# Eight more experts cast on the way into the weight ring, and a new split of the softmax sums

### What is the reference?

```python
def _gqa_attend(q, k, v, scale):          # layers 0 and 3: 2048 latent tokens, 2304 keys
    s = jnp.einsum('bhgqd,bhkd->bhgqk', q, k).astype(jnp.float32) * scale
    p = jax.nn.softmax(s, axis=-1).astype(v.dtype)
    return jnp.einsum('bhgqk,bhkd->bhgqd', p, v)
...
for i in range(DEPTH):
    h_lat = xl * (1.0 + sc1) + sh1        # the same for the context tokens
    o_lat, o_ctx = mixer(h_lat, h_ctx, ...)
    xl = layer_norm(DEEPNORM_ALPHA * xl + g1 * o_lat, ln_gain[i, 0], ln_bias[i, 0])
    h = concatenate(xc * (1.0 + csc2) + csh2, xl * (1.0 + sc2) + sh2)
    # top-1 of 4 groups, top-2 of its 8 experts, each expert 1024 -> 512 -> 1024
    y = sum over chosen experts of weight * ((silu(h @ w_gate) * (h @ w_up)) @ w_down)
    xl = layer_norm(DEEPNORM_ALPHA * xl + g2 * y_lat, ln_gain[i, 1], ln_bias[i, 1])
```

### What does the change do?

Experts whose slot is 2 or 5 (8 of them a layer, beside the 6 first ones) are no longer copied to DRAM; `wdirect` casts them from the float32 weights into their slot, on GpSimd's queue. The routing table tells each load whether it is its turn. Copies are no longer issued in the combine and output stages. In dense attention the sums of groups 0, 3 and 6 go through TensorE with a matrix of ones into the sum's PSUM bank, VectorE adds the other six, and the product that ends a call is issued three groups after the logarithm and exponential before it. `hB` has four buffers instead of two.

```diff
+DIRECT = (2, 5)
...
-    hB = [alloc("hB%d" % i, [128, 8, 128], BF16, W0 + 80 * KB + 2 * KB * i) for i in range(2)]
+    hB = [alloc("hB%d" % i, [128, 8, 128], BF16, W0 + o * KB) for i, o in enumerate((80, 82, 60, 62))]
...
         for ex in range(NSLOT, 32):
-            for q in range(3):
+            for q in range(0 if ex % NSLOT in DIRECT else 3):
                 cvq.append((i_, wc[i_][ex][:, q * 4096:(q + 1) * 4096], wsrc_of(i_)[q][ex], "wc_%d_%d" % (i_, ex)))
...
-            if t >= 4 and (i == 0 or t % 2 == 0):
-                conv_some(i, 1)
...
+                    elif z_on and gi % 3 == 0:
+                        for s_ in range(2):
+                            P.pe(lambda e, s_=s_: e.matmul(ps[zbank][:, 0:n], lhsT=ones_bf[:], rhs=pt[:, s_, 0:n],
+                                                           start=(gi == 0 and s_ == 0), stop=(G == 1 and s_ == 1)),
+                                 r=[pn[s_], "ones_bf"], w=[PS[zbank]])
...
                     if gi == min(3, G + 1):
                         run_pend()
+                    if gi == min(6, G + 1):
+                        run_late()
...
-                                P.dve(lambda e: e.tensor_tensor(out=qT[:, h, t0:t0 + n], in0=ps[ob][:, 0:n], in1=rz[:, 0:n], op=ALU.mult),
-                                      r=[PS[ob], rzn], w=[qn])
+                                return lambda: P.dve(lambda e: e.tensor_tensor(out=qT[:, h, t0:t0 + n], in0=ps[ob][:, 0:n], in1=rz[:, 0:n], op=ALU.mult),
+                                                     r=[PS[ob], rzn], w=[qn])
...
         def p3_a(t):
-            conv_some(i, 1)
...
+        def wdirect(j):
+            def go(q):
+                def f(e):
...
+                    ve, vf, vs = preg["dv"]
+                    src = wsrc_of(li)[q][bass.ds(ve, 1)].rearrange("o p n -> (o p) n")
+                    ins = e.dma_start(out=wbuf[:, bass.ds(vs + q * 4096, 4096)], in_=src, cond=vf)
...
+            for q in range(3):
+                P.dma("pool", go(q), r=["btab"], w=["Wd%d_%d" % (j, q)] + (["Bp%d" % (j - NSLOT)] if q == 0 else []), bg=True, ring="wldp")
...
+            P.cur = None
+            if 1 <= j and j - 1 + NSLOT < NB:
+                wdirect(j - 1 + NSLOT)
```

More of the change, by code:

```diff
@@ L925, in z_fin @@
                 def z_fin():
-                    if kind == 0:
+                    if kind == 0 and G > 1:
                         P.dve(lambda e: e.tensor_tensor(out=za[:, 0, 0:n], in0=za[:, 0, 0:n], in1=za[:, 1, 0:n], op=ALU.add), r=[zan], w=[zan])
-                        P.pe(lambda e: e.matmul(ps[zbank][:, 0:n], lhsT=ones_f[:], rhs=za[:, 0, 0:n], start=True, stop=True),
+                        P.pe(lambda e: e.matmul(ps[zbank][:, 0:n], lhsT=ones_f[:], rhs=za[:, 0, 0:n], start=False, stop=True),
                              r=[zan, "ones_f"], w=[PS[zbank]])
@@ L945, in layer, with run_late @@
             zcnt = [0]
+            late = []
             def run_pend():
+                run_late()
                 for zf, fn in pend:
                     zf()
-                    fn()
+                    x = fn()
+                    if x is not None:
+                        late.append(x)
                 pend.clear()
+            def run_late():
+                for x in late:
+                    x()
+                late.clear()
             ptc = [0]
@@ L1131, in p3_h @@
                   r=["hrow1", "hF%d" % k], w=["hF%d" % k])
[L1132 to L1135, removed]
+            P.act(lambda e: e.activation(out=hB[t % 4][:], in_=hF[k][:].rearrange("p (k c) -> p c k", c=8), func=AF.Identity),
+                  r=["hF%d" % k], w=["hB%d" % (t % 4)])
+            P.dma("sp", lambda e: e.dma_start(out=hd_[t * 128:(t + 1) * 128, :], in_=hB[t % 4][:].rearrange("p c k -> p (c k)")),
+                  r=["hB%d" % (t % 4)], w=["hd_%d" % t])
         def p3_r(t):
@@ L1298, in route @@
         dv(lambda e: e.tensor_scalar(out=tab[:, 2:3], in0=tab[:, 2:3], scalar1=float(WSLOT), scalar2=None, op0=ALU.mult), w=["tab"])
-        dv(lambda e: e.tensor_copy(out=tab[:, 3:4], in_=cend[:, 31:32]), w=["tab"])
+        for k in range(2):
+            dv(lambda e, k=k: e.tensor_scalar(out=tab[:, 20 + k:21 + k], in0=tab[:, 2:3], scalar1=float(DIRECT[k] * WSLOT), scalar2=None, op0=ALU.is_equal))
+        tt(tab[:, 20:21], tab[:, 20:21], tab[:, 21:22], ALU.add)
+        tt(tab[:, 20:21], tab[:, 20:21], tab[:, 1:2], ALU.mult)
+        tt(tab[:, 1:2], tab[:, 1:2], tab[:, 20:21], ALU.subtract, w=["tab"])
+        dv(lambda e: e.tensor_scalar(out=tab[:, 22:23], in0=aux[:, 256:257], scalar1=0.0, scalar2=None, op0=ALU.is_equal), r=["aux"])
+        tt(tab[:, 22:23], tab[:, 22:23], cend[:, 31:32], ALU.mult)
+        tt(tab[:, 3:4], tab[:, 22:23], tab[:, 20:21], ALU.add, w=["tab"])
         for k in range(4):
@@ L1354, in go @@
                 return ins
-            P.dma("sp", go, r=["btab"] + [z for ex in range(NSLOT, min(32, j + 1)) for z in cvn["wc_%d_%d" % (li, ex)]], w=["Wt%d" % j, "Bk%d" % (j - NSLOT)], bg=True, ring="wld")
+            P.dma("sp", go, r=["btab"] + [z for ex in range(NSLOT, min(32, j + 1)) if ex % NSLOT not in DIRECT for z in cvn["wc_%d_%d" % (li, ex)]], w=["Wt%d" % j, "Bk%d" % (j - NSLOT)], bg=True, ring="wld")
+        def wdirect(j):
+            def go(q):
+                def f(e):
+                    if q == 0:
+                        if "d" not in preg:
+                            preg["d"] = [e.alloc_register("wd%d_%d" % (z, li)) for z in range(3)]
+                        for z, col in enumerate((0, 3, 2)):
+                            e.reg_load(preg["d"][z], btab[0:1, j, col:col + 1])
+                        preg["dv"] = (e.snap(preg["d"][0], min_val=0, max_val=31), e.snap(preg["d"][1], min_val=0, max_val=1),
+                                      e.snap(preg["d"][2], min_val=0, max_val=(NSLOT - 1) * WSLOT))
+                    ve, vf, vs = preg["dv"]
+                    src = wsrc_of(li)[q][bass.ds(ve, 1)].rearrange("o p n -> (o p) n")
+                    ins = e.dma_start(out=wbuf[:, bass.ds(vs + q * 4096, 4096)], in_=src, cond=vf)
+                    drop(e, vs, q * 4096)
+                    if q == 2:
+                        x = src.offset
+                        lo = ve * (D * 512)
+                        free_vals(e, [lo] + ([x] if i_of[0] else []) + [x * vf, x * vf + vf, x * vf + vf + -1, (x * vf + vf + -1) * 4, ve, vf, vs])
+                    return ins
+                return f
+            for q in range(3):
+                P.dma("pool", go(q), r=["btab"], w=["Wd%d_%d" % (j, q)] + (["Bp%d" % (j - NSLOT)] if q == 0 else []), bg=True, ring="wldp")
         def stA(j):
@@ L1369, in stB @@
             x = j % 2
-            deps = ["Ws%d_%d" % (ex, q) for ex in range(min(j + 1, NSLOT)) for q in range(3)] + (["Wt%d" % j] if j >= NSLOT else [])
+            deps = ["Ws%d_%d" % (ex, q) for ex in range(min(j + 1, NSLOT)) for q in range(3)] + (["Wt%d" % j] + ["Wd%d_%d" % (j, q) for q in range(3)] if j >= NSLOT else [])
             for q in range(2):
@@ L1385, in f @@
                         return dmm(e, pb[:], xT[x][:, c, :], v, q * 4096 + c * 512, c == 0, c == 7)
-                    P.pe(f, r=["xT%d" % x, "btab", "Bk%d" % j] + deps, w=[pn])
+                    P.pe(f, r=["xT%d" % x, "btab", "Bk%d" % j, "Bp%d" % j] + deps, w=[pn])
             P.act(lambda e: e.activation(out=sil[x][:], in_=ps[x][:], func=AF.Silu), r=[PS[x]], w=["sil%d" % x])
@@ L1407, in f @@
                         return dmm(e, pb[:], hidT[x][:, c, :], v, 8192 + c * 1024 + half * 512, c == 0, c == 3)
-                    P.pe(f, r=["hidT%d" % x, "Bk%d" % j], w=[pn])
+                    P.pe(f, r=["hidT%d" % x, "Bk%d" % j, "Bp%d" % j], w=[pn])
             if P.cur is None:
```

### What does the profiler show before the change?

The page is one execution under the profiler, slowest core; times in us unless marked ns, Lnnn a source line. Parts: engine busy times, 40 slices in busy tenths (PEclk is TensorE's granted clock), DMA queues, the critical chain, the costliest instruction groups (busy, mean ns, idle before and its releaser), DMA issues.

```text
span 8260.3 us, 114278 instructions; the slowest of 8 cores (8069.9 to 8260.3 us)
## 1 busy us (share of the span) xinstructions
PE 5186.5 (63%) x22098; PEld 1978.6 (24%) x22098; DVE 3312.6 (40%) x4379; ACT 3031.4 (37%) x4306; POOL 949.8 (11%) x1041
## 2 busy tenths in 40 slices
PE   2766755696536645687447868856696156665880
PEld 0222223232112213232112222213232122232320
DVE  0266655222433335222441121235322647674236
ACT  0166632121226522121225855752121456642211
POOL 0011000110120100100112122110110110000001
PEclk9899976798777866899679989976798589986995
DMA  9897967796977987894878958867785750036955
GB/s 160 251 160 91 113 108 153 185 294 198 275 135 97 122 125 161 192 305 177 255 158 105 124 78 111 120 105 179 212 275 202 203 104 5 11 106 160 308 210 172
DMA packets 353696, 1343.48 MB, mean 163 GB/s; under 512 B 115776, under 2 KB 118080, under 8 KB 289088
## 3 DMA queue, kind: packets, MB, share of 16 engines
q0 software_dynamic: 112368, 554.35, 44.2%
q1 hardware_dynamic: 240592, 780.69, 29.0%
HBM read 1781.82 MB, written 562.76 MB: 284 GB/s over the span
## 4 chain that ended last, share of the span: by engine, by line
PE 43%; DMA 14%; DVE 13%; ACT 10%; issue 9%; another core or an unknown queue 5%; SPq 3%; PEldq 2%; POOL 0%; DVEq 0%; ACTq 0%; PEld 0%; POOLq 0%
PE psall L1332 16%; PE psall L906 6%; PE psall L885 4%; PE psall L761 4%; ACT Ball L892 3%; DVE zacc L918 3%; DMA h_scr<-hB 3%; DMA y_scr<-yo 2%; PE psall L457 2%; PE psall L911 2%; DMA xg<-h_scr,lst 2%; DMA hrow<-md_scr 2%; PE psall L856 1%; DMA wm<-w_mod 1%
## 5 line engine op out<-in xcount | busy, mean ns | idle before, releaser
L892 ACT ACTIVATE Ball<-psall 128x1024 bf16<-128x1024 f32 (+3 forms) x1432 | 1333.6, 960 | 335.4 <-PE psall L885 194.5
L1332 PE MATMUL psall<-wbuf,xT 128*128 x3248 | 1039.4, 385 | 91.4 <-issue 39.8
L906 PE MATMUL psall<-Ball,Vb 128*128 128x512 bf16 (+3 forms) x2864 | 873.2, 393 | 102.2 <-ACT Ball L892 89.2
L885 PE MATMUL psall<-qT,kT 64*128 64x512 bf16 (+4 forms) x2864 | 672.0, 391 | 351.8 <-ACT Ball L892 350.3
L1388 DVE TENSOR_TENSOR hid<-sil,psall 128x512 bf16<-128x512 f32 x203 | 215.6, 1062 | 1094.9 <-PE psall L1332 1011.7
L918 DVE TENSOR_TENSOR zacc<-zacc,Ball 128x1024 f32<-128x1024 f32 x512 | 626.6, 1224 | 50.9 <-ACT Ball L892 4.1
L457 PE MATMUL psall<-wm,sT 128*2 128x512 f32 x768 | 371.9, 642 | 404.3 <-DMA wm<-w_mod 348.1
L1332 PE MATMUL psall<-wbuf,hidT 128*128 x1624 | 538.1, 391 | 115.9 <-DVE hidT L1398 56.8
L761 PE MATMUL psall<-hT,wring 128*128 128x512 bf16 (+1 forms) x1920 | 446.2, 380 | 211.3 <-DMA wring<-wq_scr 178.7
L1332 PEld LDWEIGHTS psall<-wbuf,xT 128*128 128x128 bf16 x3248 | 315.0, 97 | 785.4 <-issue 771.5
L1093 PE MATMUL psall<-w_o,qT 128*128 128x512 bf16 x1120 | 369.1, 499 | 200.5 <-DVE S L1098 192.3
(11 more groups left out here) (202 smaller groups left out, 6569.9 us busy)
## 6 DMA issues: line engine op xcount, KB each, us to landing
wbuf<-wc_scr SPq DMA_DIRECT2D x179, 3072.0 KB
wc_scr<-moe_w_gate POOLq DMA_DIRECT2D x104, 1024.0 KB, 32.0
wc_scr<-moe_w_up POOLq DMA_DIRECT2D x104, 1024.0 KB, 32.1
wc_scr<-moe_w_down POOLq DMA_DIRECT2D x104, 1024.0 KB, 33.0
y_scr<-yo SPq DMA_DIRECT2D x203, 512.0 KB
wm<-w_mod SPq DMA_DIRECT2D x48, 2048.0 KB
xs_scr<-xr SPq DMA_DIRECT2D x70, 512.0 KB
cx<-xs_scr SPq DMA_DIRECT2D x70, 512.0 KB
```

The lines of the kernel that those rows point to most:

```text
L885: P.pe(lambda e, s_=s_, lhs=lhs, rhs=rhs: e.matmul(ps[b0 + s_][:, c0:c1], lhsT=lhs, rhs=rhs[:, c0:c1], start=True, stop=True), r=names, w= ...
L892: P.act(lambda e: e.activation(out=pt[:, :, c0:c1], in_=src[:, :, c0:c1], func=AF.Exp, scale=scale), r=bn, w=pn)
L906: P.pe(lambda e, s_=s_, lhs=lhs, ob=ob, first=first, last_=last_: e.matmul(ps[obanks[ob]][:, c0:c1], lhsT=lhs, rhs=pt[:, s_, c0:c1], start ...
L1332: ins = e.matmul(out_ap, lhsT=lhsT, rhs=wbuf[:, bass.ds(v + k, 512)], start=start, stop=stop)
```

### What were the times without the change?

| what | value |
|---|---|
| median of 3 runs | 8305.19 us (8302.63 to 8389.39) |
| the profiled execution | 8261.92 us, span of its slowest core 8260.3 us |
| spans of the 8 cores | 8069.9 to 8260.3 us |
| busy share PE, DVE, ACT, POOL | 63%, 40%, 37%, 11% |
| DMA queue of the casts, gathers and copies (q0) | 44.2% of 16 engines' span |
| DMA queue of SyncE (q1) | 29.0% |
| exponentials, ACT 128x1024, mean | 960 ns |
| chain that ended last: PE, DMA, DVE, ACT, issue | 43%, 14%, 13%, 10%, 9% |

### What was predicted before the run?

It took stores and loads under 84 to 88% busy DMA to bound the output stages of layers 0 to 2, and VectorE dense attention. 8305 - 270 - 40 - 140 + 100 = 7955 us, range 7780 to 8170.

### Did it help?

Faster: a run takes 4.6% less time than it did.

The kernel takes 7955.09 us, the median of 3 runs (7919.84 to 7968.37), against 8305.19 us. The ratio is 0.9538, 95% interval 0.9436 to 0.9641. The profiled execution has a span of 7918.2 us on its slowest core, core 1 (before: 8260.3 us on core 5).

The account below looks back on a forecast made before the run.

Parts of the forecast that it names:

- Copies out of the output stage: Output stages of layers 0 to 2: removing copies, with two more hB buffers, returns 270 of 333 us.
- Dense attention: Dense attention calls: VectorE loses three adds and a wait, 14.5 us falls to 12 to 12.5, some 140 us over 64 calls.
- The start: Opening of the kernel: no term; only 40 us gained in the combine stages and at each expert stage's first gather.
- The expert stage: Expert stages: direct experts lift DMA to about 90%, some come late, GpSimd issues more; 25 us lost a layer, 100 in all.
- direct weights that come late: Expert stages, strongest way to slower: each direct expert 20 us late holds TensorE, 640 us lost, 8495 us; slower 0.06.

### Why the forecast of the time was right, and two of its terms were not

The forecast was 7955 us, and 7955.09 was measured. Part of that is luck: against the 310 us that it forecast for the output and combine stages these and the start gave 521, attention gave 24 us more than forecast, and it put a loss of 359 us at 100. So 235 us of gain and 259 us of loss were missing from it, and they nearly cancel.

- **Copies out of the output stage: right.** Forecast: 270 of 333 us come back, judged by layer 3, which had run without copies in 230 us. Measured: 295 us, mean of the cores. That the stage is this short once the copies are gone is borne out by layer 3, which had none before, got only the two further buffers for the stored activations, and took 263.9 us before and 265.9 after. The other layers got both parts, so it is not shown that the buffers would have saved nothing with the copies left in. The stage went from 84 to 88% DMA busy to 62 to 64%.

- **Dense attention: right, slightly low.** Forecast: VectorE fills a call of 14.5 us, three adds and one wait of 2.8 us leave it, ACT then bounds it at 12 to 12.5 us, 140 us in all. Measured: 164 us (5 us of loss in layer 1 taken off), of which layer 3, with 32 calls, gave 73.7, 2.3 us a call. In the profile VectorE's wait before the last product fell from 30.4 us in eleven calls to 0.0 in twelve, and VectorE now waits for the exponentials. Layer 0 fell by 94.7 us with as many copies beside its attention as before (55), and layers 1 and 2, with the same copies and an unchanged body, did not move.

- **The start: left out.** The forecast counted 40 us for all combine stages and the first gathers together, and nothing for the opening of the kernel. Measured: the three combine stages gave 92 us and the stage before the first projection fell from 387.2 to 252.9 us. Nothing had held GpSimd back there: it began copying 3.86 us into the run, SyncE stood 65 and 71 us in two issues, and TensorE's first modulation product waited 159.3 us for its weights. With the first copy at 275.4 us that wait is 16.8 us. The step that failed was to look for copies only in stages whose rows had been read.

- **The expert stage: right in sign, wrong in size and in mechanism.** Forecast: 100 us lost, from direct weights that come late, and DMA at about 90%. Measured: 359 us lost, the largest single movement of any column, and DMA at 84% in layer 0. TensorE names no late weights among its longest waits. It waited for token gathers: behind the first gather of each stage 326.5 us in 27 waits on the core read, whose expert stages grew by 377 us, and 290 us in the mean of the cores, where it had been 0 to 17. Two things make a gather late. It goes through the queue that now carries the casts: one issued behind a direct expert's three transfers landed after 35.1 us where the one before it had taken 6.3, and another after 53.5. And it is issued later: GpSimd first waits for a block to be done before it casts into the slot, and the gather stands behind that in its program, so it follows 12.5 us behind the freeing of its buffer instead of 0.8, and its lead fell from 34 us to 23 on the core read. The weights have five blocks' time, the gathers do not. The step that failed charged the direct load with its cost on the DMA engines (20 us for 3 MB, from a mean over the whole run) and its own lead, and left out what stands behind it, in the queue and in GpSimd's program. A second part was not foreseen at all: copies of attention weights that the output stage no longer issues now go out in the first blocks of the expert stage of layers 0 and 1, and two gathers behind them cost 84 of the 326.5 us (73 in the mean of the cores). The Trainium skill, page "DMA: Bandwidth & Descriptors", section "Two DMAs through the same engine are not ordered", has the rule that fits: within one queue of one DMA engine, descriptors start in order. The trace agrees: the casts' 384 packets start from 3124.9 us on, and the first packet of the gather issued behind them starts at 3152.9.

- **The remainder.** The gather waits leave some 50 of the 377 us on that core. The same 3168 gate and up products were busy for 1047.1 us where they had been for 1016.6 on that core before, and the granted clock of the expert stage of layer 0 was 0.87 where it had been 0.94. After a wait TensorE is slower: the eight transposes at 3161.15, behind 12.65 us of waiting, took 1.01 us, those at 3139.25 0.61. The rest was not traced to a cause.

The main cause of the outcome, then: with the copies to DRAM taken out, the output stages gave back 295 us, the start 134 and the combine stages 92, 521 in all. The new sums gave 164 us. The expert stages took 359 us of it away again, and 290 of these are waits for gathers, issued behind the direct casts or the leftover copies and later than before. All this is read from two traces and compared layers, not from kernels with one part undone. What stays open: whether gathers issued eight blocks ahead, or merely ahead of the direct load of their block, would give the loss back, or whether late weights and DMA bandwidth would then take their place; and how much of the relief in the combine stages is the fewer copies, since all three had 8 copies before and none after, and the one in layer 3 moved by only 4 us where the others moved by 47 and 41.

### What carries over to other kernels?

Before bulk transfers are moved onto a queue, look at what small, latency-bound transfers it already carries, and compare their lead with the time that the bulk ahead of them takes to land: here 23 us against 35 in the case shown. Look also at what the issuing engine must wait for before it reaches them: here a gather that waited for nothing before now stands behind a wait, and lost 12 us of its lead in every block. Background copies with no dependency run as early as their engine's program allows, so look at the first microseconds of the run and not only at the stages where the source puts them. A layer that lacks one part of a change serves as an experiment that is already in the trace, once the rest, such as the number of copies in each stage, has been counted.

### What the traces showed of the hardware that was not expected

- Two issues of small loads held SyncE for 65.32 and 70.58 us at the start, while up to six 1 MB casts were under way; the same instruction took 0.27 to 6.34 us at the start of the changed kernel. Here the casts showed up as a long issue on another queue, and not only as a late landing.

- In layer 3's attention after the change, cores 0 and 1 were granted a clock of 0.79 and 0.80 and cores 2 to 7 one of 0.95 to 0.98. Windows of 6290 to 6880 us, the changed kernel, core 1 and then core 6:

```profile
6290.00:6880.00 590.00, 515.61 (x2054) 204.69 (x2055) 314.07 (x360) 418.20 (x553) 46.55 (x40) 0.80 0.04 10
```

```profile
6290.00:6880.00 590.00, 466.28 (x2106) 187.22 (x2144) 330.02 (x376) 429.71 (x576) 46.52 (x40) 0.98 0.05 13
```

The granted clock of cores 0 and 1 is recorded there as 0.8125 of full speed nearly throughout, that of the other six as 1.0. In the first half of layer 0's attention it was cores 2 and 3 that had 0.8125. Each core of this die had 895 to 1005 us of it in the run, no core of the other die had any, and in the kernel before no core at all. That layer's projections and attention (layer 3) took 631.0 and 632.9 us on cores 0 and 1 and 591.6 to 594.6 on the others, where all eight had 673.6 to 677.7 before: at the higher clock the new split gains about 83 us (2.6 us a call), at the lower one about 45. The Trainium skill, page "TensorE: Matmul & The Clock Gate", section "Seeing it yourself", gives 13/16 as the rate to which a peak-current limit takes a whole die under dense matmuls of three or more cores. The trace agrees on the rate, 0.8125, and not on the whole die: cores 2 and 3 stood at 1.0 through most of this window. That the current was the cause is not shown.
